# Two layers of a hybrid decoder: the 64-slot expert jobs multiply fp32 weights unsplit, two 64-column tiles in turn

**Profiler page.** How to read it: one execution, slowest core, us unless ns; L and a number is a source line. 1 busy time by engine, 2 the same in 40 slices (tenths; PEclk the granted TensorE clock), 3 DMA queues, 4 the chain that set the end, 5 groups by cost and what they waited for, 6 DMA issues and landing times.

```text
span 1408.9 us, 17938 instructions
## 1 busy us (share of the span) xinstructions
PE 1340.9 (95%) x6767; PEld 1111.2 (79%) x6767; DVE 1127.2 (80%) x868; ACT 929.4 (66%) x727; POOL 22.8 (2%) x25
## 2 busy tenths in 40 slices
PE   5999999999999968999999999999999999999997
PEld 5987888888798846777788888777888877888875
DVE  4567454444466689999999889999889999888997
ACT  4453444333345367998896768986678887767884
POOL 0001000000000020000000000000000000000000
PEclk9999999999999979999999999999999999999999
DMA  9743565555465279999999999999999999999991
GB/s 362 241 151 120 162 212 179 181 196 181 141 205 176 94 299 383 404 409 409 402 409 408 403 396 398 402 409 409 388 374 369 403 409 408 396 385 355 407 402 53
DMA packets 137515, 439.98 MB, mean 312 GB/s; under 512 B 7136, under 2 KB 21472, under 8 KB 137184
## 3 DMA queue, kind: packets, MB, share of 16 engines
q1 hardware_dynamic: 136432, 435.75, 82.0%
q10 hardware_dynamic: 1008, 3.15, 0.6%
HBM read 437.82 MB, written 1.05 MB: 311 GB/s over the span
## 4 chain that ended last, share of the span: by engine, by line
PE 60%; DVE 27%; issue 10%; ACT 2%; DMA 0%; POOL 0%; DVEq 0%; POOLq 0%; ACTq 0%
PE ps_all L1326 17%; PE ps_all L1328 17%; PE ps_all L1327 17%; DVE raw_lo L828 13%; DVE masks_lo L828 5%; DVE late_lo L828 2%; DVE h_slot_lo L828 1%; DVE rows_sb_lo L828 1%; ACT w_hi L559 1%; DVE act_s L1056 1%; DVE act_even L1065 1%; PE ps_all L1721 1%; PE ps_all L1676 1%; PE ps_all L1677 1%; PE ps_all L1598 1%
## 5 line engine op out<-in xcount | busy, mean ns | idle before, releaser
L828 DVE TENSOR_TENSOR raw_lo<-raw,w_hi 128x2048 fp32r<-128x2048 f32 (+1 forms) x270 | 601.0, 2263 | 129.3 <-ACT w_hi L559 129.1
L559 ACT ACTIVATE w_hi<-raw 128x2048 fp32r<-128x2048 f32 (+1 forms) x270 | 496.8, 1888 | 15.9 <-PE ps_all L1328 15.7
L1681 PE MATMUL ps_all<-w_hi,job_hi 128*128 128x512 f32 x560 | 221.7, 396 | 0.0
L1326 PE MATMUL ps_all<-raw_lo,h_all 128*128 128x512 f32 (+2 forms) x512 | 198.9, 388 | 10.5 <-DVE raw_lo L828 5.5
L1328 PE MATMUL ps_all<-w_hi,h_all 128*128 128x512 f32 (+2 forms) x512 | 196.1, 383 | 0.0
L1327 PE MATMUL ps_all<-w_hi,h_all 128*128 128x512 f32 (+2 forms) x512 | 195.8, 382 | 0.0
L828 DVE TENSOR_TENSOR masks_lo<-masks,w_hi 128x2048 fp32r<-128x2048 f32 x72 | 162.6, 2287 | 3.7 <-ACT w_hi L559 3.7
L1680 PE MATMUL ps_all<-raw_lo,job_hi 128*128 128x512 f32 x360 | 147.7, 410 | 15.6 <-DVE raw_lo L828 9.6
L559 ACT ACTIVATE w_hi<-masks 128x2048 fp32r<-128x2048 f32 x72 | 134.8, 1909 | 6.6 <-PE ps_all L1328 6.6
L1328 PE MATMUL ps_all<-w_hi,job_hi 128*128 128x512 f32 x336 | 132.4, 394 | 0.0
L1327 PE MATMUL ps_all<-w_hi,job_lo 128*128 128x512 f32 x336 | 132.0, 393 | 0.0
(11 more groups left out here) (277 smaller groups left out, 2023.1 us busy)
## 6 DMA issues: line engine op xcount, KB each, us to landing
raw<-in_l_we_gate SPq DMA_DIRECT2D x74, 1024.0 KB, 10.6
raw<-in_l_we_up SPq DMA_DIRECT2D x64, 1024.0 KB, 11.7
raw<-in_l_we_down SPq DMA_DIRECT2D x54, 1024.0 KB, 12.0
masks<-in_l_we_down SPq DMA_DIRECT2D x34, 1024.0 KB, 12.9
masks<-in_l_we_gate SPq DMA_DIRECT2D x30, 1024.0 KB, 11.6
raw<-in_l_w_in SPq DMA_DIRECT2D x24, 912.0 KB, 5.3
h_slot<-in_l_we_up SPq DMA_DIRECT2D x16, 1024.0 KB, 10.8
rows_sb<-in_l_we_up SPq DMA_DIRECT2D x16, 1024.0 KB, 11.6
```

The source lines that it names most:

```text
L559: nc.scalar.activation(slot(w_hi, s % SPLIT_SLOTS, cols), place[:, 0:cols], ACT.Copy).then_inc(hi_ready, 1)
L828: v.tensor_tensor(low_place(s, job)[:, 0:cols], raw_place(s, job)[0][:, 0:cols], slot(w_hi, s % SPLIT_SLOTS, cols), ALU.subtract).then_inc ...
L1326: mm(dst, a_hi, b_lo, start=start, stop=False)
L1681: last = mm(dst, job_part(job_hi, kk), hi, start=False, stop=kk == KT - 1)
```

**Old kernel.**

| | before |
|---|---|
| median of three runs | 1411.39 us (1410.09 to 1411.64) |
| profiled execution, its own time | 1410.95 us |
| its span in the trace | 1408.9 us |
| mean granted TensorE clock | 0.986 of 2.4 GHz |
| TensorE busy (share of the span) | 1340.9 us (95%) |
| VectorE busy | 1127.2 us (80%) |
| ScalarE busy | 929.4 us (66%) |
| read from HBM | 437.82 MB, 311 GB/s over the span |

**Computes.**

```python
def swiglu(h, w_gate, w_up, w_down):
    return (jax.nn.silu(h @ w_gate) * (h @ w_up)) @ w_down

def moe_swiglu(h, router, we_gate, we_up, we_down):      # we_gate, we_up: (8, 1024, 3584); we_down: (8, 3584, 1024)
    logits = (h @ router).astype(F32)
    top_val, top_idx = lax.top_k(logits, TOP_K_EXPERTS)
    gates = jax.nn.softmax(top_val, axis=-1)
    dense_gate = jnp.sum(jax.nn.one_hot(top_idx, N_EXPERTS, dtype=F32) * gates[..., None], axis=-2)
    out = jnp.zeros_like(h)
    for e in range(N_EXPERTS):
        out = out + dense_gate[..., e:e + 1].astype(h.dtype) * swiglu(h, we_gate[e], we_up[e], we_down[e])
    return out
```

**Patch.** In the narrow jobs the split goes away, of the weights and of the tokens. A unit is multiplied as it landed, in float32, with 64 stationary columns. The blocks of the contraction with an even number write to partitions 0 to 63 of a bank and those with an odd number to partitions 64 to 127 of the same bank; `fold` then adds the halves as before. The loop over the column halves is now outside the loop over the contraction blocks. The tables of the narrow jobs are moved, mostly to earlier units. Wide jobs multiply as before; their splits no longer have narrow splits ahead of them, and their counters are numbered anew. Two tensors share their place in memory with two others (`narrow_rows` with `job_hi`, `narrow_up` with `job_lo`), and `narrow_act` with `act_even`. Before the first job no unit is split, and the table of the jobs is made before the narrow pass and not between its splits.

```diff
-GATE_COPY_AT, UP_COPY_AT = (7, 15, 25, 34), (11, 19, 31, 35)
-NARROW_TURN_AFTER = (11, 11, 20, 21, 31, 32, 36)
+GATE_COPY_AT, UP_COPY_AT = (4, 12, 20, 31), (8, 16, 28, 32)
+NARROW_TURN_AFTER, PAIR_SILU_AT = (9, 10, 17, 18, 29, 30, 33), (10, 11, 18, 19, 30, 31, 34)
...
@@ ScalarE, wide_pass
-                    split_hi(MOE_AT + i, job, n0 + (i - SPLIT_SLOTS + 1))
-                    if i == GATHERED_AT:
-                        gathered_high(job, narrow=False)
+                    if i == 0:
+                        gathered_high(job)
+                    split_hi(MOE_AT + i, job, n0 + (i - SPLIT_SLOTS + 1 if i >= SPLIT_SLOTS else i - SPLIT_SLOTS + 1 - JOB_UNITS))
@@ ScalarE, narrow_pass
-                    if last or i >= 3:
-                        split_hi(MOE_AT + i, job, n0 + (i - SPLIT_SLOTS + 1))
...
-                        if i == PAIR_PARTS_AT[c]:
-                            pair_high(c)
+            def gathered_rows(job):
+
+                act.wait_ge(gathered, 2 * job + 2)
+                nc.scalar.activation(narrow_rows[:, 0:KT * NARROW], narrow_gathered, ACT.Copy).then_inc(h_ready, 2)
@@ ScalarE, before the first job
-            split_hi(MOE_AT)
             norm_sums(0, x_written, 2 * TT + 1)
-            split_hi(MOE_AT + 1)
@@ VectorE, narrow_pass
-                    if last or i >= 3:
-                        split_lo(MOE_AT + i, job, m0 + i)
...
-                        if i == PAIR_PARTS_AT[c]:
-                            pair_low(c)
@@ VectorE, before the first job
-            split_lo(MOE_AT)
             add_residual(0, tile_done, 3)
...
-            split_lo(MOE_AT + 1)
             turned_lo(3, (2, 3))
@@ TensorE, narrow_pass, multiply
-                    unit_ready(m0 + i)
-                    for k in range(n):
-                        for half in range(4 // n):
+                    place, landed, count = raw_place(MOE_AT + i, job)
+                    bank = {"gate": 0, "up": up_bank(m), "down": 4}[kind]
+                    pe.wait_ge(landed, count)
+                    for half in range(4 // n):
+                        for k in range(n):
                             kk = n * h + k
-                            hi, lo = unit_weights(i, n, k, half)
+                            side = (kk % 2) * NARROW
+                            w = place[:, k * (UNIT // n) + half * BANK:k * (UNIT // n) + (half + 1) * BANK]
                             if kind == "down":
...
-                                mm(dst, job_part(job_hi, kk), lo, start=kk == 0, stop=False)
-                                last = mm(dst, job_part(job_hi, kk), hi, start=False, stop=kk == KT - 1)
+                                x, first, end = narrow_rows[:, kk * NARROW:(kk + 1) * NARROW], kk < 2, kk >= KT - 2
+                            last = mm(ps[side:side + NARROW, bank + half, :], x, w, start=first, stop=end)
```

151 lines of the change are left out of this document (55 added, 96 removed).

**Effect.** The kernel now needs 2.2% less time.

The changed kernel takes 1380.56 us, median of four runs (1379.39 to 1381.58), against 1410.92 for the kernel before on the same chip. The ratio is 0.9784 (95% interval 0.9772 to 0.9796): 2.2% faster. Forecast were 1376 us in a range of 1360 to 1440, and "faster" with a chance of 0.71. The profiled execution took 1379.39, with a span of 1377.3 us and a granted clock of 0.986 of 2.4 GHz.

A forecast was written before the change was run, and what follows sets the result against it. VectorE was taken to bound narrow jobs, TensorE wide ones. TensorE's sum gave 1364, the transfers' 1354; 1361 was taken, plus 12.8 of tail for a 1373.8 span, about 1376 us, range 1360 to 1440.

The forecast's parts named there:

- The unit: Narrow jobs on TensorE: four float32 matmuls take 1.72 us if two column tiles overlap, 3.44 if they take turns; 1.72 taken.
- The start: Ahead of the first job two low-part splits leave the chain: first expert matmul at 514.8 instead of 518.24.
- The switch of the tile size: TensorE going between half tiles and whole array, 22 times a narrow job: 0.16 us each, 3.5 us a job (the drains).
- The rest of the narrow job: TensorE's turning with `fold`, gather and scatter in a narrow job stay as before: 20 us.
- The wide job: TensorE takes 122 us in each wide job, as before the change.
- bubble: First wide job's start: TensorE waits 4.2 us for the first unit's splitting, counted once.
- The transfers' sum: From about 518, 322 units at 406 GB/s take 832 us: last landing about 1352, last matmul ends at 1354.
- The choice between the sums: TensorE's sum ends later than the transfers' but holds drains and bubble in full, so 1361 taken for the last expert matmul.
- TensorE's sum: 514.8 + 2 x 95.8 + 4.2 + 3 x (122 + 95.8) = 1364 for the last expert matmul.
- Tiles in turn: Rival: narrow jobs' column tiles don't overlap, unit 3.44 us; formula 1011 + 210u gives 1734 span, 1736 us; chance 0.17.
- Partial overlap: Rival: half tiles in narrow jobs can't hide their stationary load, unit 2.16 us, time 1467 us; chance 0.08.
- That the transfers stay at 396 or 384 GB/s: Rival: HBM itself gives the old transfer rate; 1388 us at 396 GB/s, about 1414 at 384; chance 0.06.

The follow-up runs named there:

- one_side: Changed kernel with every float32 matmul of the narrow jobs writing to partitions 0 to 63, one tile only: 1716.42 us.
- half_columns: Changed kernel with each narrow matmul taking 256 of its 512 columns, transfers as before: 1374.85 us.
- half_bytes: Changed kernel with 38 of 42 units of a narrow job transferring half their bytes, matmuls using that half twice: 1365.2 us.
- even_only: Changed kernel without the odd contraction blocks' matmuls in the narrow jobs: 1376.94 us.
- unrolled_places: Changed kernel with 3rd to 6th job's passes written out, six more first-job units fetched ahead and wide splits in halves: 1369.48 us.
- half_splits: Changed kernel with each wide unit split in two halves, so the first matmuls wait for half a split: 1381.15 us.
- unrolled: Changed kernel with the passes of the 3rd to 6th job written out, so no engine returns to the loop's beginning: 1378.6 us.
- both: Changed kernel with six more first-job units fetched ahead into the places of `w_hi`, and wide units split in halves: 1374.67 us.

**Why the prediction was right, and where it was not.**

**The unit: right.** 1.72 us was taken and 1.717 measured, 3.44 was the bound and one_side has 3.43. The reading of the earlier trace rows as two halves at full rate each carried over from halves of the contraction to halves of the output columns.

**The start: right.** First expert matmul at 514.8 forecast, 514.55 measured; first freed place at 518, measured 518.27. Other variants have 516.0 for the first (below), so that it came so close is in part luck.

**The switch of the tile size: mis-sized.** 0.16 us was taken for each of 22. In the trace the start after the last unit record comes 0.523 instead of 0.429 us later when a whole-array matmul follows, and 0.205 instead of 0.110 the other way round. That is 0.095 each, about 2 us a job and not 3.5. The trace before is a check: a scatter's last matmul is followed by the next narrow one after 0.226 us there, without a change of the tile size, and after 0.326 in the changed kernel. The Trainium skill's rule (TensorEngine Tiling (Array Packing), Key Properties), that a change of tiling mode drains the array, agrees with this trace in kind.

**The rest of the narrow job: mis-sized.** A narrow job took 92.3 us up to its last matmul, against 95.8. Less 42 units of 1.717 and 2 us of switches, 18 us are left for turns, gather and scatter, where 20 were taken.

**The wide job: mis-sized.** 122 us was taken over from before, and a bubble of 4.2 counted once, since "later TensorE is behind the transfers by more than that". It was not: the first units of the second and third wide job landed only at 924.80 and 1143.66, when TensorE was at the last but one narrow unit. The jobs took 123.3, 124.0 and 124.1, as at each of three wide starts 7 or 8 records run at 0.43 apart instead of 0.23, about 1.6 us, and ahead of the second and third stands a pause of 2.6 to 2.8 us between starts. So the pair came out right (217.7, 218.7 and 216.6 against 217.8) by luck, with terms wrong in opposite directions. The first two jobs took 197.0 with a bubble of 5.0, against 195.8 with one of 4.2.

**Where the gain comes from: shares off.** The first two jobs were to give 17 us and the pairs up to 4 each. They gave 12 and 16 in all.

**VectorE: mis-sized, without effect.** 4 us of work in a narrow job were forecast, less than a tenth; 11.5 of 94 us were measured, 12%. It bounds nothing there.

**The transfers' sum: wrong by 5 us.** The last landing was forecast for 1352, and half_columns, which has only the transfers in its way, has it at 1357.2, although its first place came free at 516.77. 322 units from there to 1357.2 are 402 GB/s, and not 406. The full stretches hold 406 to 407. About 3 us are lost at the end, and 1.2 MB beside the 337.66 of the units are moved in this time, worth 3 us more. Three windows of the changed kernel, 3 us each, with the share of the DMA engines and GB/s as the last numbers:

```profile
1348.00:1351.00 3.00, 3.00 (x16) 0.86 (x12) 0.42 (x1) 0.11 (x1) 0.00 (x0) 1.00 1.02 406
...
1351.00:1354.00 3.00, 3.00 (x52) 2.70 (x50) 0.00 (x0) 0.00 (x0) 0.00 (x0) 1.00 0.69 280
...
1354.00:1357.00 3.00, 3.00 (x16) 1.05 (x16) 0.00 (x0) 0.00 (x0) 0.00 (x0) 1.00 0.46 190
```

From 1351 on the rate falls to 280 and 190, and with it the mean busy share of the 16 DMA engines, to 0.69 and 0.46. I read this as some of them being done before others.

**The choice between the sums: the step that failed.** TensorE's sum gave 1364 for the last expert matmul, and 1364.5 was measured. That it came so close is luck: with its transfers nearly out of the way TensorE ended at 1350.1 (half_bytes), 14 us below its sum, and the waits for transfers and splits made up for the terms that were too large. I took 1361 because the other sum was lower and drains and bubble were "in full". The runs show that with two resources within 10 us the end lies above both floors (1359.2 and 1350.1), not between the sums. This choice makes 3.5 of the 4.6 us by which the time was missed. Most of the rest is the median's distance from the profiled run, 1.2 us where 0.4 was taken; the tail of 12.8 us and the 2.1 around the span came as forecast.

**The rivals.** Tiles in turn would give 1736 by the formula, and one_side measured 1716: a narrow job took 164.4 us where the formula has 168, by the two terms that were too large. Partial overlap is refuted by one_side and even_only together. That the transfers stay at 396 or 384 GB/s is refuted by 406 to 407 in five stretches: the old rate was for want of free places. (With 384 GB/s that rival's sum is 1414 of span and so a time of 1416. The low end of the range is a little low for what it is said to be: no drains and 409 GB/s add up to 1362.)

**What stays open.** Why the clock falls after some pauses and not after others: in unrolled_places a distance of 3.65 us between matmul starts had no slow records at 704.5, and the same distance at 922.0 had 13. And why the first expert matmul comes at 514.5 in some variants and at about 516.0 in others (eight of the twelve, among them even_only, half_splits and unrolled). No run told these apart. Nor does a run separate the two things that the change does for a narrow job, VectorE's relief and the shorter unit; by the earlier trace rows VectorE had 99.97 us of 100 to do before and TensorE 96.34, so that the first was needed for the second to show, but this is argued.

**What to carry to other kernels.**

Price a matmul whose stationary side has 64 columns by the tile it leaves idle: two column tiles doubled the rate here, and float32 unsplit became cheaper than two fp32r passes and their splits. Where two resources have sums within a few per cent, take the later one in full, and don't average: here the end lay 5 us above the later of the two floors, as the two alternated in who waits. And look at what became free with the change: the six places of the splits gave 5.9 us more, and with halved splits and the loop's passes written out it was 11 us in all.

**What the runs showed of the hardware.**

- Two float32 matmuls of 64 stationary columns in different column tiles start 7 ns apart and take 0.429 us together for 512 columns and one record each. If two of the same tile stand behind each other in the program, the pairs still form, 57 ns apart.
- Going from half tiles to the whole array and back costs 0.095 us each way (0.523 instead of 0.429, 0.205 instead of 0.110).
- TensorE's return to the beginning of a loop can show as 2.4 to 3.2 us between two matmul starts although all operands are ready (half_bytes at 1133.53 and 915.18), where entering the loop shows 0.5. Behind matmuls that last twice as long it shows nothing (one_side at 1129.21, 0.52). Two returns are worth 5.2 us in unrolled_places against both.
- After pauses of 2 to 5 us at the wide starts 7 or 8 records run at the 1.2 GHz level in the changed kernel, about 1.6 us in all, and up to 13 in other variants; in some cases none do (even_only at 1148.26, after 2.3 us between starts).
- The last 6 us of a long stream of transfers run at 280 and then 190 GB/s, after 406.
